# Centred-mean pooling of two channel groups per PSUM tile, with x loaded ahead of the constants and the bank turn set at two places

### What does this kernel compute?

```python
def mixer_layer(x, mod, ...):                        # twice (DEPTH = 2), then a final rmsnorm
    h = rmsnorm(x, g_norm) * (1 + scale) + shift     # scale, shift, gate from silu(c) @ w_mod + b_mod
    u = h @ w_in                                     # 1024 -> 2816
    cq, ckv_raw, kr, g_mla, px, g_pool, cb, cc, ch, g_conv = split(u)
    q = rmsnorm(cq) @ w_uq; k_nope, v = split(rmsnorm(ckv_raw) @ w_ukv)   # with cached context ahead
    attn = softmax(q_nope k_nope + q_rope k_rope) @ v                     # 4 heads, 1024 queries, 1536 keys
    pool = pool_mix(px, pool_w, pool_s)
    conv = cb * short_conv(cc * ch, conv_w)
    mixed = concat(silu(g_mla) * attn, silu(g_pool) * pool, silu(g_conv) * conv)
    return x + gate * (mixed @ w_out)

POOL_WINDOWS = (2, 4, 8, 16)                         # 4 groups of 64 channels
def pool_mix(p, pool_w, pool_s):
    # pooled[t, g] = mean of p over a window of POOL_WINDOWS[g] positions around t, minus p[t, g]
    y = einsum('btgc,gcd->btgd', pooled, pool_w)     # each group its own 64 x 64 product
    return y * pool_s
```

### Which lines change?

- A tile `pool` has two groups: the products of one go to PSUM partitions 0 to 63, those of the other to 64 to 127, term by term in alternation. So there are four such tiles in a layer and not eight, each copied by ScalarE over 128 partitions to `pooledT`, which is a buffer of its own now.
- A tile `pooly` is one product of 128 by 128, with the weights of the two groups on the diagonal (`pwblk`), in place of two products over 64 rows.
- The three small constants that the modulation needs (`CONST_A`) are loaded by ScalarE's queue at its start; SyncE's queue begins with x.
- At the first values tile the turn of banks is set so that the stage's last tile takes bank 5; ahead of the drain it is set to 0.

```diff
@@ -100,8 +100,8 @@
         prep.append(("qn" if i % 2 == 0 else "qr", h, half))
         if i % 2 == 1:
             prep.append(("kn", i // 4, 1 + i // 2 % 2))
-        if i % 4 == 3:
-            prep.append(("pool", 0, i // 4))
+        if i % 8 == 7:
+            prep.append(("pool", 0, i // 8))
     conv = []
     n = 0
     for li in (3, 4, 5):
@@ -121,7 +121,7 @@
                     if conv:
                         steps.append(conv.pop(0))
                 n += 1
-    late = [("pooly", 0, 0), ("pooly", 0, 1)] + [("pool", 1, g) for g in range(4)] + [("pooly", 1, 0), ("pooly", 1, 1)]
+    late = [("pooly", 0, 0), ("pooly", 0, 1)] + [("pool", 1, c) for c in range(2)] + [("pooly", 1, 0), ("pooly", 1, 1)]
     late = prep + late
     for kt in range(12):
         steps.append(("v", kt))
@@ -143,6 +143,10 @@
                 due -= 8
                 out.append(("mod",) + pieces.pop(0))
     return out + [("mod",) + p for p in pieces]
+
+
+
+TILE_STEPS = ("win", "px", "v", "pool", "pooly", "kn", "qn", "qr", "mod")
 
 
 def unit(u):
@@ -242,7 +246,8 @@
         krall = sb("krall", (128, NKEY), BF)
         ckvall = sb("ckvall", (128, 2, NKEY), BF)
         poolA = sb("poolA_s", (128, 2176), BF)
-        pwpad = [sb("pwpad%d" % i, (128, 4, 128), BF) for i in range(DEPTH)]
+        pwblk = [sb("pwblk%d" % i, (128, 2, 128), BF) for i in range(DEPTH)]
+        pooledT = sb("pooledT", (128, 2, 512), BF)
         cs = sb("cs_s", (128, T), F32)
         wq = sb("wq", (128, 3, 1024), BF)
         wkv = sb("wkv", (128, 2, 1024), BF)
@@ -278,7 +283,6 @@
         pxtok = work[:, W_PX:W_PX + 1024].bitcast(BF)
         ckvT = work[:, W_CKV:W_CKV + 2048].rearrange("p (a b) -> p a b", a=2)
         krT = work[0:64, W_KR:W_KR + 1024]
-        pooledT = work[64:128, W_KR:W_KR + 1024].bitcast(BF).rearrange("p (a b) -> p a b", a=4)
         rs = [work[:, W_RS + i * 1024:W_RS + (i + 1) * 1024] for i in range(2)]
         ropeA, ropeB = work[0:64, W_ROPE:W_ROPE + 512], work[0:64, W_ROPE + 512:W_ROPE + 1024]
 
@@ -514,23 +518,24 @@
                         ins = e.matmul(psG[b], ckvall[:, k, kt * 128:(kt + 1) * 128], wkv[:, k, 512:1024],
                                        start=(k == 0), stop=(k == 1))
                 elif kind == "pool":
-                    _, jh, g = tile
+
+                    _, jh, c = tile
                     for s, v in at("pe", "poolA", ("px out", l, 2 if jh == 0 else 3)):
                         e.wait_ge(s, v)
                     for jj in range(4):
-                        j = jh * 4 + jj
-                        terms = pool_terms(j, g)
-                        for ti, (i, col, first, n) in enumerate(terms):
-                            ins = e.matmul(psG[b][0:64, jj * 128 + first:jj * 128 + first + n],
-                                           pxtok[:, i * 256 + g * 64:i * 256 + g * 64 + 64], poolA[:, col:col + n],
-                                           start=(ti == 0), stop=(ti == len(terms) - 1))
+                        terms = [pool_terms(jh * 4 + jj, 2 * c + gg) for gg in range(2)]
+                        for ti in range(len(terms[0])):
+                            for gg in range(2):
+                                i, col, first, n = terms[gg][ti]
+                                ch = i * 256 + (2 * c + gg) * 64
+                                ins = e.matmul(psG[b][gg * 64:gg * 64 + 64, jj * 128 + first:jj * 128 + first + n],
+                                               pxtok[:, ch:ch + 64], poolA[:, col:col + n],
+                                               start=(ti == 0), stop=(ti == len(terms[0]) - 1))
                 elif kind == "pooly":
                     _, half, c = tile
-                    for gg in range(2):
-                        g = 2 * c + gg
-                        for s, v in at("pe", "poolconst", ("pooled", l, half, g)):
-                            e.wait_ge(s, v)
-                        ins = e.matmul(psG[b], pwpad[l][64:128, g, :], pooledT[:, g, :], start=(gg == 0), stop=(gg == 1))
+                    for s, v in at("pe", "poolconst", ("pooled", l, half, c)):
+                        e.wait_ge(s, v)
+                    ins = e.matmul(psG[b], pwblk[l][:, c, :], pooledT[:, c, :], start=True, stop=True)
                 elif kind == "kn":
                     _, h, kb = tile
                     for k in range(2):
@@ -577,6 +582,10 @@
 
                             banks.turn = 2
                     elif step[0] in ("v", "pool", "pooly", "kn", "qn", "qr"):
+                        if step == ("v", 0):
+
+                            steps = stage_steps(l)
+                            banks.turn = (6 - sum(s[0] in TILE_STEPS for s in steps[steps.index(step):])) % 8
                         small_tile(l, step)
 
             def scores(l, u):
@@ -668,6 +677,8 @@
                     if s >= 5 and s % 2 == 1:
                         spread(l, (s - 5) // 2)
 
+
+                banks.turn = 0
                 wout(l, 0, 0, 6)
                 values(l, 13)
                 spread(l, 14)
@@ -808,13 +819,13 @@
                         e.activation(out=knT[h][:, kb * 512:(kb + 1) * 512], in_=psG[banks.of[name]],
                                      func=AF.Copy).then_inc(sig("a_kn", ("free", name), ("kn out", l, h, kb)), 1)
                     elif step[0] == "pool":
-                        _, jh, g = step
-                        name = ("pool", l, jh, g)
-
-                        for s, v in at("act", name, ("pooly", l, 0, g // 2) if jh else ("Ofull", l - 1, 15) if l else None):
+                        _, jh, c = step
+                        name = ("pool", l, jh, c)
+
+                        for s, v in at("act", name, ("pooly", l, 0, c) if jh else ("pooly", l - 1, 1, c) if l else None):
                             e.wait_ge(s, v)
-                        e.activation(out=pooledT[:, g, :], in_=psG[banks.of[name]][0:64, :], func=AF.Copy).then_inc(
-                            sig("a_pool", ("free", name), ("pooled", l, jh, g)), 1)
+                        e.activation(out=pooledT[:, c, :], in_=psG[banks.of[name]], func=AF.Copy).then_inc(
+                            sig("a_pool", ("free", name), ("pooled", l, jh, c)), 1)
                     elif step[0] == "v":
                         kt = step[1]
                         name = ("v", l, kt)
@@ -828,7 +839,7 @@
 
                 for s, v in at("act", ("Sc", l, u), ("PT", l, u - 5) if u > 4 else ("win used", l, 5),
                                ("rec", l, (u - 4) // 2) if u > 3 else ("rec", l - 1, 15) if l else None,
-                               ("pool", l, 1, 3), ("qr", l, 3, 1), ("st", l, 0)):
+                               ("pool", l, 1, 1), ("qr", l, 3, 1), ("st", l, 0)):
                     e.wait_ge(s, v)
                 e.activation(out=prob[u % 5], in_=ssb[u % 2], func=AF.Exp, scale=-1.0, bias=lowest[:, u % 4:u % 4 + 1],
                              accum_out=sums[:, u % 4:u % 4 + 1]).then_inc(sig("a_exp", ("exp", l, u)), 1)
@@ -876,6 +887,9 @@
                         last_square(c, 3)
                     last_rstd(3)
 
+
+            for n in CONST_A:
+                e.dma_start(out=small[n][:], in_=dr[n][:]).then_inc(sig("constA", "const A", by=16), 16)
             for s, v in at("act", "const A"):
                 e.wait_ge(s, v)
             e.activation(out=scb[:], in_=small["cvec"][:], func=AF.Silu).then_inc(sig("a_scb", "scb"), 1)
@@ -1265,7 +1279,7 @@
             e.memset(ones[:], 1.0).then_inc(sig("d_init", "ones"), 1)
             e.memset(epsT[:], EPS).then_inc(sig("d_init", "eps"), 1)
             for l in range(DEPTH):
-                e.memset(pwpad[l][:], 0.0).then_inc(sig("d_init", "zero pw"), 1)
+                e.memset(pwblk[l][:], 0.0).then_inc(sig("d_init", "zero pw"), 1)
             for c in range(8):
                 for s, v in at("dve", ("x", c)):
                     e.wait_ge(s, v)
@@ -1385,7 +1399,8 @@
                     e.wait_ge(s, v)
                 for l in range(DEPTH):
                     for g in range(4):
-                        e.dma_start(out=pwpad[l][64:128, g, (g % 2) * 64:(g % 2) * 64 + 64],
+                        r = (g % 2) * 64
+                        e.dma_start(out=pwblk[l][r:r + 64, g // 2, r:r + 64],
                                     in_=dr["pool_w"][l, g, :, :]).then_inc(sig("constp", "poolconst", by=16), 16)
 
             def split(l, p):
@@ -1493,8 +1508,6 @@
 
         @block.sync
         def _(e):
-            for n in CONST_A:
-                e.dma_start(out=small[n][:], in_=dr[n][:]).then_inc(sig("constA", "const A", by=16), 16)
             for c in range(8):
                 e.dma_start(out=xT[:, c, :], in_=dr["xT"][c * 128:(c + 1) * 128, :]).then_inc(
                     sig("x%d" % c, ("x", c), by=16), 16)
@@ -1516,7 +1529,7 @@
                 for u in range(NU):
                     p = u // 2
 
```

(2 more changed lines are left out.)

### Where does the old version spend its time?

The page is one execution under the profiler, slowest core; times in us unless marked ns, Lnnn a source line. Parts: engine busy times, 40 slices in busy tenths (PEclk is TensorE's granted clock), DMA queues, the critical chain, the costliest instruction groups (busy, mean ns, idle before and its releaser), DMA issues.

```text
span 481.9 us, 9256 instructions; the slowest of 8 cores (477.2 to 481.9 us)
## 1 busy us (share of the span) xinstructions
PE 444.5 (92%) x3004; PEld 239.4 (50%) x3004; DVE 315.1 (65%) x515; ACT 253.8 (53%) x393; POOL 101.6 (21%) x198
## 2 busy tenths in 40 slices
PE   1559999999999799999999999999999999999993
PEld 0124456545443356556554344744443566566582
DVE  2238318857575969997437626657665999996477
ACT  3500049431427858888327767131327888885442
POOL 0630020711517112222403000000316122222000
PEclk9959989999999989999999999999999999999997
DMA  7999999998459999999977974234049799999027
GB/s 192 223 167 171 175 186 155 166 188 122 76 88 137 166 170 196 178 197 187 114 131 125 149 142 88 45 109 89 0 88 142 139 191 183 196 184 173 0 102 250
DMA packets 118751, 69.66 MB, mean 145 GB/s; under 512 B 104220, under 2 KB 106908, under 8 KB 117040
## 3 DMA queue, kind: packets, MB, share of 16 engines
q0 software_dynamic: 11760, 32.29, 42.1%
q1 hardware_dynamic: 106944, 36.77, 39.6%
HBM read 69.35 MB, written 6.82 MB: 158 GB/s over the span
## 4 chain that ended last, share of the span: by engine, by line
PE 77%; DVE 7%; DMA 7%; issue 4%; ACT 3%; SPq 1%; POOL 0%; DVEq 0%; ACTq 0%; POOLq 0%
PE psS L470 18%; PE psO L614 9%; PE psS L588 8%; PE psS L627 8%; PE psS L593 8%; PE psO L470 5%; PE psS L547 3%; DMA work<-w_mod 3%; DMA xT_s<-xT 2%; PE psS L411 2%; PE psS L539 1%; PE psS L326 1%; DVE xT_s L1209 1%; DMA work<-work 1%; PE psO L547 1%
## 5 line engine op out<-in xcount | busy, mean ns | idle before, releaser
L1165 DVE TENSOR_SCALAR_CACHE_REDUCE work<-psS 128x1536 f32<-128x1536 f32 x64 | 111.8, 1754 | 18.9 <-PE psS L593 8.4
L470 PE MATMUL psS<-hT,ring 128*128 128x512 bf16 x432 | 101.8, 382 | 1.6 <-ACT hT L753 1.2
L833 ACT ACTIVATE work<-work,lowest 128x1536 bf16<-128x1536 f32 x52 | 81.4, 1567 | 5.6 <-DVE work L1165 5.0
L588 PE MATMUL psS<-knT,qnT 128*128 128x512 bf16 x192 | 73.5, 383 | 4.0 <-ACT hT L823 1.9
L593 PE MATMUL psS<-krall,qrT 68*128 68x512 bf16 x192 | 73.5, 383 | 0.0
L470 PEld LDWEIGHTS psS<-hT,ring 128*128 128x128 bf16 x432 | 41.5, 98 | 51.2 <-issue 4.9
L614 PE MATMUL psO<-work,hT 128*128 128x256 bf16 x384 | 47.7, 274 | 2.2 <-DMA work<-work 2.2
L614 PEld LDWEIGHTS psO<-work,hT 128*128 128x128 bf16 x384 | 37.5, 98 | 14.0 <-issue 3.1
L627 PE MATMUL psS<-mixT,ring 128*128 128x512 bf16 x176 | 39.6, 379 | 0.0
L1408 POOL TENSOR_TENSOR work<-work,mixT 128x256 f32<-128x256 f32 x32 | 21.5, 671 | 80.1 <-ACT work L840 80.1
L790 ACT ACTIVATE mixT<-psS,bias 128x512 bf16<-128x512 f32 x13 | 8.4, 690 | 49.6 <-DVE bias L928 42.6
(11 more groups left out here) (204 smaller groups left out, 695.8 us busy)
## 6 DMA issues: line engine op xcount, KB each, us to landing
ring<-w_in POOLq DMA_DIRECT2D x9, 1024.0 KB, 14.0
xT_s<-xT SPq DMA_DIRECT2D x8, 512.0 KB, 9.7
ring<-w_out POOLq DMA_DIRECT2D x4, 1024.0 KB, 9.6
work<-w_mod POOLq DMA_DIRECT2D x13, 256.0 KB, 11.3
mslot<-w_mod POOLq DMA_DIRECT2D x13, 256.0 KB, 14.9
ring<-w_in POOLq DMA_DIRECT2D x4, 512.0 KB, 11.9
ckvT_out<-work SPq DMA_DIRECT2D x4, 512.0 KB, 5.5
ring<-w_mod POOLq DMA_DIRECT2D x8, 256.0 KB, 10.9
```

Of the source, the lines that this page charges most:

```text
L470: ins = e.matmul(psG[b], slot[:, k * w + off:k * w + off + 128], hT[:, k, hsl(half)], start=(k == 0), stop=(k == 7))
L588: e.matmul(psG[b], qnT[h][:, t * 128:(t + 1) * 128], knT[h][:, c * 512:(c + 1) * 512], start=True, stop=False)
L833: e.activation(out=prob[u % 5], in_=ssb[u % 2], func=AF.Exp, scale=-1.0, bias=lowest[:, u % 4:u % 4 + 1], accum_out=sums[:, u % 4:u % 4 + ...
L1165: e.tensor_scalar(out=ssb[u % 2], in0=psS[u % 2][:, :], scalar1=1.0, scalar2=None, op0=ALU.mult, op1=ALU.min, accum_out=lowest[:, u % 4:u ...
```

### What were the times without the change?

| | |
|---|---|
| time, median of 3 runs | 485.17 us (482.61 to 486.47) |
| profiled execution: time, span of its slowest core | 483.48 us, 481.9 us (core 5) |
| spans of the eight cores | 477.2 to 481.9 us |
| busy: TensorE, its weight loads | 444.5 us (92%), 239.4 us (50%) |
| busy: VectorE, ScalarE, GpSimd | 315.1 us (65%), 253.8 us (53%), 101.6 us (21%) |
| chain that ended last, by engine | PE 77%, DVE 7%, DMA 7%, issue 4%, ACT 3% |

### Faster or slower?

Run time went down by 0.94%.

The changed kernel takes 478.75 us (median of 5, 478.63 to 479.91); the kernel before, run beside it, 483.2 us (median of 5, 482.61 to 486.47; its first three executions are those with the median of 485.17 us from which the forecast was counted). The ratio is 0.9906, with a 95% interval from 0.9887 to 0.9924: about 4.5 us less.

A forecast was written before the change was run, and what follows sets the result against it. It took TensorE to bound the projection stage, with ScalarE's evictions next to it at the end, and loads the opening; 1.5 us (first layer), 3.5 us (second) and 1.2 us (opening) sum to 6.2 us, giving 479 us, range 474.5 to 483.

The forecast's parts named there:

- 3.5 us in the second layer: Second layer: of some 3 us plus up to 1.1 us saved per layer by pooling and turn, 3.5 us counted.
- the 1% that it called likelier than not: Whole kernel: faster by over 1% given chance 0.63, within 1% 0.32, slower 0.05.
- the wait for the last evictions: End of the projection stage: first scores wait 0.95 us for the values' last evictions; the set turn removes it.
- the attention only shifts: Attention behind the scores: TensorE is without gaps there, so it only starts earlier; no size given.
- the tail's 3 us: Stage's tail, per layer: fewer pool tiles, half pairs and no wait for the last evictions give some 3 us.
- 2.3 us of fewer tiles and products: TensorE in the stage's tail: two pool tiles fewer (1.1 us) and four half pairs (an estimated 1.2 us).
- the second engine: Stage's tail: ScalarE's evictions come next to TensorE; two fewer (1.2 us), so ScalarE doesn't take the gain back.
- The step that groups in column halves overlap: Pool tiles: two groups in column halves overlap at least partly, halving the eight tiles and evictions per layer.
- The first layer's term: First layer: 1.5 us counted, since the values product's 2.16 us wait for transposes grows while weights land.
- The opening's term: Opening: x loads ahead of three constants start about 1.3 us earlier, GpSimd's weight loads follow; 1.2 us counted.
- Setting the turn before the drain is worth about nothing: Ahead of the drain: setting the turn of banks there brings about nothing.
- The forecast's worst case: Column halves run one after the other, earlier transposes meet weight loads; ends near 488 us; slower given chance 0.05.

### Why was the prediction right in its time and wrong in three of its steps?

The forecast was 479 us, from 6.2 us of gain: 3.5 us in the second layer, 1.5 us in the first, 1.2 us in the opening. Measured were 478.75 us and a gain of 4.5 us, or 0.94%, just short of the 1% that it called likelier than not. That the time agrees to 0.3 us is partly luck: the forecast counted from 485.17 us, and the kernel before took 483.2 us beside the changed one, so a gain 1.7 us too large met a start 2.0 us too high.

**The main cause of the gain is the shorter pooling, with banks that let scores and drain start at once; only the second layer keeps it.** Up to the first scores of the two layers 3.6 and 4.2 us are saved, 7.8 us in all, and with three weight loads taken out of both kernels the change is worth 7.9 us. From the start of its projections to the first values tile the second layer takes 98.80 us instead of 100.08, and from there to the first scores 8.80 instead of 11.69. That is 4.2 us less, as the forecast had it (3 us in the tail and up to 1.1 us ahead of it). Without the turns of banks, and with the last values tile in bank 0 as before, that layer's tail was 10.04 us: 1.65 us less than before, and the turn at the values gave another 1.24 us, where the forecast put the wait for the last evictions at 0.95 us. Behind the first scores 0.7 us are given back, where a product with values waits for transposed probabilities; the forecast had said that the attention only shifts.

**That the tail's 3 us came out is two errors that cancel.** The forecast added 2.3 us of fewer tiles and products and 0.95 us of evictions, and looked for the second engine in ScalarE. On the slowest cores TensorE was busy for 7.63 us of the first layer's tail instead of 10.52, so the work shrank by 2.9 us. But a wait of 1.1 us for VectorE came in, in both layers: with fewer tiles in the turn a product with pooling weights takes a bank that VectorE empties only behind its convolution steps. That 1.1 us a layer is still there to be had; no run tried it.

**The step that groups in column halves overlap was right, and more fully than assumed.** A tile with 22 products took 0.54 us like one with 11; so one eviction and half the pool tiles' time went. With the products issued group by group the tile took 0.55 us, and there too the first products of both groups had begun within its first 0.02 us. The Trainium skill, "TensorEngine Tiling (Array Packing)", section Key Properties, says that different tiles of the array can load weights and multiply in parallel; the trace agrees with these 0.54 us for twice the work.

**The first layer's term was mis-sized: of 1.5 us nothing was left, and 0.8 us more went.** The forecast named the mechanism, transposes that meet weight loads, but took only part of the gain off for it. The change saved 3.6 us ahead of the first scores there. Then the first product with values came 14.24 us behind the first minimum instead of 11.33, because four transposes took 11.64 us to issue, while the last of ten weight loads issued at the start of the tail were still landing (the last three 16.4 us after issue, by the median); before, on the same core, the transposes took 8.26 us to issue. TensorE stood idle there for 3.94 us, and went on at a granted clock of 0.50, that is 1.2 GHz, over the next 4.5 us. That second price was not in the sum at all; 55.67 instead of 54.42 us from there to the drain shows it. On seven of the eight cores the clock fell so (0.50 to 0.63 over 4.5 us), before on two. Taking three of these loads away showed the cause: the changed kernel fell to 474.41 us, 4.3 us less, with the clock at 1.00, while the kernel before fell only from 483.97 to 482.31 us. The Trainium skill, "Trainium Kernel Development and Optimization", section Key Constraints, says that DMAs from the queues of SyncE, ScalarE and GpSimd run on the same 16 engines and interleave; these runs show its price here.

**The opening's term was wrong: 1.2 us forecast, none found in the time.** The kernel before with the constants moved, and nothing else, took 483.88 us beside 483.97 (ratio 0.9983 to 1.0020). The failing step was to read the start of an issue as the start of everything behind it. x's issues began 1.4 us earlier, but its last piece was taken up at a median of 18.9 us instead of 19.4, and the constants landed later, after 9.6 us on one core instead of 6.1. The first tile of the input projection behind the norms did start 1.0 us earlier, at 87.0 us by the median, but from there to the first layer's first product with values that kernel took 1.0 us more. In the changed kernel's profile that tile started 1.3 us earlier, with a spread of 84.4 to 87.8 us over its cores; in the six traced kernels with x ahead it started 0.2 to 1.3 us earlier than before. So something is gained in the opening, and no run shows that it reaches the end.

**"Setting the turn before the drain is worth about nothing" was wrong.** The turn before the drain is the line that makes the output projection begin in bank 0. The forecast compared with the kernel before, where the drain happened to begin in bank 1, which was free. With the turn set at the values tiles alone, the drain begins in bank 4, under the last scores: the kernel took 485.32 us, no faster than before. By stretches that is 2.15 us more ahead of the first layer's drain, 1.67 us in it and 1.9 us ahead of the second's: a wait of 2.1 us in each layer, and in the first a slower clock behind it. Without both turns the kernel took 486.37 us, slower than before (ratio 1.0034 to 1.0067): fewer tiles shift every later tile's bank, and without the turns the waits around the drains cost more than pooling won.

**What stayed open.** With 1.2 us for the opening and 1.5 us for the first layer gone, 3.5 us of the sum are left, and 4.5 us were measured; the interval of the ratio (0.9887 to 0.9924, 3.7 to 5.5 us) doesn't quite reach that. In the profiled executions the median core takes 3.3 us less from the first tile behind the norms to the end, and reaches that tile 1.3 us earlier. Whether x ahead of the constants has a part in that 1.3 us in the changed kernel, though it brought no time alone, wasn't tried.

The forecast's worst case, halves one after the other and transposes that eat the gain, came half true: the second part did, in one layer of two.

### What carries over to other kernels?

When banks are taken in turn, the number of tiles decides where every later tile lands: after a change that removes tiles, work out which bank the last ones, the first scores and the drain take, or a gain of 4 us a layer is lost to a wait of 2.1 us in another stage and the slower clock behind it, and ask which engine empties the bank that a tile takes. Before counting an earlier start as a gain, see what else is in flight at the new time: here weight loads, on the DMA engines that the next step needs. A stall of TensorE can cost more than its length, so look at the granted clock behind it: a wait of 2.1 us cost 3.8 us in one layer and 2.1 us in the other.

### What did the runs show of the hardware?

- Short matmuls in the two column halves ran side by side in either order: 22 in 0.54 us in alternation, 22 in 0.55 us in groups of two or three, 11 in 0.54 us in one half. In groups, too, the second half's first product began within 0.02 us of the first half's, ahead of two that the program puts between them.
- After 3.94 us without work TensorE was granted 0.50 of its clock for the next 4.5 us; after 2.09 us without work the mean over the next 2.7 us was 0.58, which made that stall of 2.1 us cost 3.8 us. The same wait of 2.09 us in the second layer of that core left the clock at 1.00, and so did 2.30 us without work on another core of the changed kernel.
- An eviction of 512 fp32 columns took ScalarE 0.59 us over 64 partitions and 0.60 us over 128.
